# A head's segment interleaved by a literal list of steps instead of even spreads

### What is the reference?

```python
# attention, per head; only the selected keys count
logits = q @ k_sel.T * HEAD_DIM_A ** -0.5 - slope * dist
p = softmax(where(valid, logits, -inf)); o_a = (p @ v_sel) * silu(z_A)

# gated delta rule, per head, chunk by chunk
q, k = l2norm(q) * DK_B ** -0.5, l2norm(k)
decay = exp(gc[:, None] - gc[None, :])            # causal, gc = cumsum(g)
a_mat = strict(kb @ k.T * decay)                  # kb = k * beta
u, w = solve(a_mat + I, [v * beta, kb * exp(gc)]) # triangular
v_new = u - w @ S
o = (q * exp(gc)) @ S + (q @ k.T * decay) @ v_new
S = S * exp(gl) + kd.T @ v_new
o_b = rmsnorm(o, gnorm_w) * silu(z_B)
```

### What does the change do?

`segment_order` now returns one literal list, the same for every segment, filtered by which tracks exist there. The multiset of steps is the same, and each track keeps its steps; only their positions against each other differ. The semaphore waits are computed from the order, as before. The old order around t = 6 read `A_bias 6, A_logits2 6`, and around t = 7 `A_bias 7, A_logits2 7`, `N_unit` stood at levels 17 and 20, and `D_solve_sample` at level 23. The old order of the sample steps ran `D_turn 1, E_sample_turn 0, D_turn 2, A_bias 0, D_turn 3, E_sample_new 0, A_max 0, D_turn 4, E_sample_out 0`, and later `E_sample_back 0, D_gram 0, A_turn_p 0, N_turn 0, D_decay 2, A_bias 1, E_sample_back 1`.

```diff
--- before.py
+++ after.py
@@ -908,10 +908,35 @@
                 dve.wait_ge(acted, 6)
 
 
-def spread(steps, begin, end):
-
-    n = max(len(steps) - 1, 1)
-    return [(begin + (end - begin) * i / n, step) for i, step in enumerate(steps)]
+ORDER = """
+A_logits 0, N_tails 0, E_sample_state 0, D_keys 0, D_turn 0, D_turn 1, A_bias 0, A_max 0, D_turn 2, D_turn 3, E_sample_turn 0, D_turn 4,
+E_sample_new 0, D_decay 0, A_exp 0, D_decay 1, E_sample_out 0, D_gram 0, D_decay 2, A_logits 1, A_turn_p 0, D_gram 1, E_sample_back 0, N_turn 0,
+D_decay 3, A_bias 1, E_sample_back 1, N_turn 1, E_state 0, A_max 1, D_gram 2, E_read 1, A_values 0, N_turn 2, E_square 8, D_decay 4, N_turn 3,
+A_exp 1, A_scale 0, E_state 1, D_gram 3, D_decay 5, N_turn 4, D_gram 4, D_decay 6, E_read 2, A_logits 2, D_gram 5, N_turn 5, D_decay 7, D_gram 6,
+A_turn_p 1, A_bias 2, E_square 0, A_turn_o 0, A_max 2, D_decay 8, N_turn 6, A_values 1, A_exp 2, E_state 2, D_gram 7, D_gram 8, A_scale 1, A_logits 3,
+E_read 3, D_first 0, E_square 1, A_turn_p 2, E_state 3, D_first 1, D_first 2, N_turn 7, D_level 0, E_read 4, E_square 2, A_bias 3, A_turn_o 1,
+N_turn 8, D_level 1, D_level 2, D_level 3, E_state 4, D_level 4, E_read 5, E_square 3, A_max 3, D_level 5, A_values 2, E_state 5, A_exp 3, A_scale 2,
+A_logits 4, A_turn_p 3, A_bias 4, E_read 6, E_square 4, D_level 6, A_logits2 4, E_state 6, D_level 7, A_bias2 4, N_squares 0, E_read 7, E_square 5,
+D_level 8, D_level 9, A_turn_o 2, A_max 4, E_state 7, D_level 10, A_values 3, D_level 11, A_exp 4, N_sum 0, D_level 12, E_square 6, A_scale 3,
+A_logits 5, E_square 7, A_turn_p 4, A_bias 5, D_level 13, N_sum 1, A_logits2 5, D_level 14, A_turn_p2 4, D_level 15, A_bias2 5, D_level 16,
+A_turn_o 3, A_max 5, D_level 17, A_values 4, D_level 18, A_exp 5, N_norms 0, A_scale 4, A_logits 6, A_turn_p 5, A_bias 6, P_norms 0, D_level 19,
+A_logits2 6, D_level 20, A_turn_p2 5, P_out 0, A_bias2 6, A_turn_o 4, A_max 6, D_level 21, D_level 22, P_out 1, A_values 5, D_level 23, D_level 24,
+A_exp 6, N_unit 0, D_level 25, D_level 26, A_scale 5, P_out 2, A_logits 7, A_turn_p 6, A_bias 7, D_level 27, D_level 28, D_solve_sample 0,
+A_logits2 7, A_turn_p2 6, A_bias2 7, D_solve 0, A_turn_o 5, D_solve 1, D_solve 2, A_max 7, D_solve 3, A_values 6, A_exp 7, A_scale 6, A_turn_p 7,
+D_solve 4, D_solve 5, N_unit 1, A_turn_p2 7, A_turn_o 6, D_solve 6, D_solve 7, A_values 7, A_scale 7, A_turn_o 7
+"""
+
+
+def allowed(h, name):
+
+    if name[0] in "EP":
+        return h > 0
+    if name[0] == "U":
+        return h != H - 1
+    return h < H - 1 if name[0] == "N" else h < H
+
+
+STEPS = [(step.split()[0], int(step.split()[1])) for step in ORDER.split(",")]
 
 
 def segment_order(h):
@@ -919,45 +944,7 @@
 
 
 
-
-
-    track = []
-    if h < H:
-        grams = [("D_decay", 0)]
-        for t in range(1, TILES):
-            grams += [("D_decay", t), ("D_gram", t - 1)]
-        grams += [("D_gram", TILES - 1)]
-        levels = [("D_level", s) for s in range(len(LEVEL_STEPS) + LAG)]
-        track += [(62, ("D_solve_sample", 0))]
-        track += spread([("D_keys", 0)] + [("D_turn", i) for i in range(5)], 0, 8)
-        track += spread(grams, 9, 27) + spread([("D_first", g) for g in range(len(QUADS))], 27.5, 30)
-        track += spread(levels, 31, 68) + spread([("D_solve", t) for t in range(NT)], 69, 82)
-
-        def score(t):
-            return [("A_logits", t), ("A_bias", t), ("A_max", t), ("A_exp", t)]
-
-        def attend(t):
-            a = t + 1 if t + 1 < NT else None
-            a2 = a if t >= 3 else None
-            turn_o = t - 1 if t else None
-            turn_p2 = t if t >= 4 else None
-            steps = [("A_logits", a), ("A_turn_p", t), ("A_bias", a), ("A_logits2", a2), ("A_turn_p2", turn_p2), ("A_bias2", a2),
-                     ("A_turn_o", turn_o), ("A_max", a), ("A_values", t), ("A_exp", a), ("A_scale", t)]
-            return [step for step in steps if step[1] is not None]
-
-        track += spread(score(0), 3, 9) + spread(attend(0) + attend(1) + attend(2), 10, 36)
-        track += spread(sum([attend(t) for t in range(3, NT)], []) + [("A_turn_o", NT - 1)], 37, 83)
-        if h + 1 < H:
-            track += [(10, ("N_tails", 0))] + spread([("N_turn", t) for t in range(TILES)], 12, 33)
-            track += spread(NORMS, 38, 58)
-    if h:
-        sample = [("E_sample_state", 0), ("E_sample_turn", 0), ("E_sample_new", 0), ("E_sample_out", 0), ("E_sample_back", 0), ("E_sample_back", 1)]
-        states = [("E_state", 0)]
-        for t in range(1, NT):
-            states += [("E_read", t), ("E_square", t - 2 if t > 1 else NT), ("E_state", t)]
-        states += [("E_square", NT - 2), ("E_square", NT - 1)]
-        track += spread(sample, 2, 13) + spread(states, 14, 47) + spread(FINISH, 49, 60)
-    return [step for _, step in sorted(track, key=lambda item: item[0])]
+    return [step for step in STEPS if allowed(h, step[0])]
 
 
 QUADS = [(0, 4), (4, 8), (8, 9)]
```

### Where does the old version spend its time?

The page is one execution under the profiler, slowest core; times in us unless marked ns, Lnnn a source line. Parts: engine busy times, 40 slices in busy tenths (PEclk is TensorE's granted clock), DMA queues, the critical chain, the costliest instruction groups (busy, mean ns, idle before and its releaser), DMA issues. The chain is left out here.

```text
span 3110.6 us, 44001 instructions
## 1 busy us (share of the span) xinstructions
PE 2867.9 (92%) x16419; PEld 2571.1 (83%) x16419; DVE 1416.3 (46%) x2772; ACT 920.5 (30%) x1882; POOL 845.8 (27%) x604
## 2 busy tenths in 40 slices
PE   5999999999999999999999589999999885799997
PEld 4899889989899898989999477778887773487876
DVE  4000010093186886757530166666776652325253
ACT  6111111232322313221211344444444431223221
POOL 4222112112112121212112233323343310255553
PEclk9999889999999999999999799999999995699999
DMA  3222212212222121212122411121121103446553
GB/s 126 76 78 76 66 53 66 63 54 63 60 59 64 55 67 43 81 52 75 58 68 67 142 47 67 51 74 60 47 67 51 51 31 81 165 149 233 173 186 129
DMA packets 249330, 254.40 MB, mean 82 GB/s; under 512 B 35896, under 2 KB 199264, under 8 KB 247888
## 3 DMA queue, kind: packets, MB, share of 16 engines
q1 hardware_dynamic: 237836, 208.43, 22.4%
q10 hardware_dynamic: 11360, 44.23, 3.5%
HBM read 190.11 MB, written 62.51 MB: 81 GB/s over the span
## 5 line engine op out<-in xcount | busy, mean ns | idle before, releaser
L523 PE MATMUL bank<-hH,wL 128*128 128x384 f32 (+1 forms) x2544 | 853.5, 336 | 12.6 <-POOL wL L369 12.6
L524 PE MATMUL bank<-hL,wH 128*128 128x384 f32 (+1 forms) x2544 | 852.3, 335 | 0.0
L525 PE MATMUL bank<-hH,wH 128*128 128x384 f32 (+1 forms) x2544 | 852.2, 335 | 0.0
L369 POOL TENSOR_TENSOR wL<-raw,wH 128x512 fp32r<-128x512 f32 (+1 forms) x244 | 316.1, 1295 | 1327.8 <-ACT wH L385 1327.8
L523 PEld LDWEIGHTS bank<-hH,wL 128*128 128x128 f32 (+1 forms) x2544 | 478.1, 188 | 16.8 <-POOL wL L369 12.8
L524 PEld LDWEIGHTS bank<-hL,wH 128*128 128x128 f32 (+1 forms) x2544 | 478.1, 188 | 1.0
L525 PEld LDWEIGHTS bank<-hH,wH 128*128 128x128 f32 (+1 forms) x2544 | 478.0, 188 | 0.8
L385 ACT ACTIVATE wH<-raw 128x512 fp32r<-128x512 f32 (+1 forms) x244 | 153.9, 631 | 899.6 <-PE bank L525 776.2
L2051 POOL TENSOR_TENSOR owL<-oraw,owH 128x2048 fp32r<-128x2048 f32 x48 | 224.7, 4682 | 254.1 <-ACT owH L2073 254.1
L1214 POOL TENSOR_TENSOR Bm<-A,keep_level 128x512 f32<-128x512 f32 x168 | 181.7, 1111 | 277.2 <-PE big L1462 165.9
L2112 PE MATMUL ob<-owH,mL 128*128 128x512 f32 x576 | 225.8, 392 | 24.3 <-POOL owL L2051 24.3
(11 more groups left out here) (311 smaller groups left out, 4368.3 us busy)
## 6 DMA issues: line engine op xcount, KB each, us to landing
raw<-in_w_in SPq DMA_DIRECT2D x240, 256.0 KB, 2.8
oraw<-in_w_out SPq DMA_DIRECT2D x48, 1024.0 KB, 5.1
proj_scratch<-cbuf ACTq DMA_DIRECT2D x28, 576.0 KB, 2.8
proj_scratch<-region ACTq DMA_DIRECT2D x24, 576.0 KB, 3.1
y<-proj_scratch SPq DMA_DIRECT2D x24, 576.0 KB, 4.9
mraw<-mix_scratch SPq DMA_DIRECT2D x12, 768.0 KB, 5.2
x<-in_x_prompt SPq DMA_DIRECT2D x8, 1024.0 KB, 4.8
out_y_prompt<-yv ACTq DMA_DIRECT2D x16, 512.0 KB, 5.9
```

The lines of the kernel that those rows point to most:

```text
L369: pool.tensor_tensor(wL[c % 2][:, :, 0:width], raw[c][:, :, 0:width], wH[c % 2][:, :, 0:width].bitcast(F32), ALU.subtract).then_inc(low_re ...
L523: pe.matmul(o, low, hH[:, kk, tok], start=first, stop=False)
L524: pe.matmul(o, high, hL[:, kk, tok], start=False, stop=False)
L525: last = pe.matmul(o, high, hH[:, kk, tok], start=False, stop=end)
```

### How fast was the old version?

| what | value |
| --- | --- |
| median of 3 runs | 3113.92 us (3110.13 to 3118.19) |
| profiled execution, own time | 3112.3 us |
| its span | 3110.6 us |
| mean granted TensorE clock | 0.955 |
| TensorE matmul busy over the span | 2867.9 us (92%) |
| VectorE / ScalarE / GpSimd busy | 1416.3 / 920.5 / 845.8 us |

### Did it help?

The kernel now needs 1.4% less time.

The kernel with the list takes 3075.06 us (median of 4 runs, 3057.85 to 3077.34) against 3113.36 us for the kernel before, measured anew (median of 4). The ratio is 0.9864 with a 95% interval of [0.9825, 0.9902]: 38.3 us faster. The forecast was 3098 us, with a range of 3082 to 3113; the direction was right and the size was missed by more than a factor of two.

A forecast was written before the change was run, and what follows sets the result against it. TensorE was taken to bound the kernel; per segment 2.2 us at the logits bank plus 0.5 at the turn bank less 0.7 in sample steps gave 2.0, times eight 16 us: 3113.9 - 16 = 3098 us, range 3082 to 3113.

The forecast's parts named there:

- That TensorE bounds the loop and only its idle time can move: Head loop: TensorE busy 73.66 of 80 us, no instruction changes, so only 7.5 us idle per 95 us segment can move.
- 2.2 of the 3.1 us at the logits bank back: Logits matmul waiting for VectorE to empty the single bank: level steps put between recover 2.2 of 3.1 us per segment.
- 0.5 of 1.5 us at the turn bank back: Shared turn bank waiting for ScalarE's copy: parting some turns recovers 0.5 of 1.5 us per segment.
- 0.7 us lost in the sample steps: `E_sample_back 1` comes sooner after `E_sample_back 0`, and `E_sample_out` has two decay matmuls ahead: 0.7 us lost per segment.
- Times eight: Net gain of 2.0 us per segment, taken for all eight segments with attention and solve: 16 us.
- The first part offers little, as VectorE is nearly full there: First part of a segment: little more to gain, since VectorE is busy 7.75 of 8 us at the peak.
- The counter-case of 3126 us: VectorE delays sample chain and turns, `N_unit` the attention tail: 3.5 us new waits per segment; slower by over 0.3%: chance 0.09.

### Why the prediction had the direction and missed the size

The forecast was a gain of 16 us, 3098 us in all; measured were 38.3 us, 3075.06 us. A step of the forecast failed: that only TensorE's idle time can move. A segment lost 4.4 us, of which 2.9 us were idle time. The terms summed from that idle time were too small as well, 2.0 us against 2.8 us.

**The cause.** The gain comes from the second part of a segment, from the first level step on. With the list's order there alone the head loop took 789.5 us, against 830.2 us before and 793.5 us with the whole list; with the list's order in the first part alone it took 840.8 us, half of that loss at the joint of the two orders. The largest single piece is the logits bank. TensorE came to the second piece of logits while VectorE still had to do the update of the last level step (0.68 us) and the add that empties the bank (0.68 us). It waited 3.1 us per segment; with the list no such wait is listed. Moving only these three TensorE steps behind one level or solve step in the old order took the loop from 830.2 to 813.6 us and an inner segment (between the first of the eight and the last full one) from 95.7 to 93.8 us, and putting them back in the list took the loop from 793.5 to 812.4 us and the segment from 91.3 to 94.0 us. So this one adjacency is worth 16.6 to 18.9 us of the loop's 36.7, about half. The other half is placed in the second part by the runs and named below from the waits that changed, but no run took those apart one by one.

**That TensorE bounds the loop and only its idle time can move.** The first half was right: moving those three steps in the old order took 2.1 us of TensorE's waits away and shortened the segment by 1.9 us, and putting them back in the list added 2.3 us of waits and lengthened it by 2.7 us. The second half was the step that failed in kind. Idle time fell by 2.9 us per segment, but the segment by 4.4. The other 1.5 us are counted as busy. The trace shows part of the reason: matmuls of 128 columns of one group start 0.11 us apart and are shown 0.275 us long, so in a chain 0.165 us of each lie under the next, and before a wait they do not. A wait thus costs about 0.165 us more than its idle row says, as an estimate from these durations. There were 13 named waits per segment before and 9 after, which makes 0.7 us. In the list with the second pieces of logits put back, three more waits with 2.3 us of idle cost 2.66 us, an excess of 0.12 us each.

The starts of the matmuls, which do not depend on modelled ends, account for the rest. Between waits they follow each other at a fixed distance, 0.11 us for 128 columns, 0.22 us for 256 and 0.43 us for 512. What an inner segment has beyond these distances is 12.5 us before and 8.1 us after: the whole 4.4 us. Of these 2.9 us are idle rows, 0.7 us is that excess of the waits that went, and 0.8 us are stops of under 0.15 us, which no row of waits lists: 3.2 us per segment before, 2.5 us after. Most of that stood ahead of the attention's value matmuls, with seven short stops of 1.0 us in all before and two of 0.1 us after. Their weight loads show it too, over five segments before and then after:

```profile
L1402 PEld LDWEIGHTS big<-keep_vN,PT 128*128 128x128 f32 x360 | 43.3, 191 | 3.8 <-issue 2.1 <-ACT PT L1257 1.6
```

```profile
L1389 PEld LDWEIGHTS big<-keep_vN,PT 128*128 128x128 f32 x360 | 43.4, 192 | 0.4
```

The Trainium skill, "TensorE: Matmul & The Clock Gate", section "Step-by-step: what each phase is for", says that the drain of one matmul overlaps the fill of the next, which is why a lone matmul costs more than one in a stream. The trace's 0.11 us spacing against a modelled length of 0.275 us agrees with it.

**2.2 of the 3.1 us at the logits bank back.** The mechanism was right and the term too small: all 3.1 us went. The level steps put between were priced at several matmuls of 0.275 us; their starts are 0.11 us apart, so a step of twelve takes about 1.3 us (an estimate from that spacing) and just about covers the update and the add, 1.4 us. The place was told wrongly, as the pieces of logits for t = 6 and 7. The long waits stand at t = 5 (1.38 us) and t = 6 (1.48 us), and t = 7 is worth only 0.23 us. At t = 5 the old list has `P_norms` between the two steps, and `P_norms` has no part on TensorE, so for TensorE they were adjacent too.

**0.5 of 1.5 us at the turn bank back,** the PSUM bank that the transposes share. Mechanism right, sized too small: the wait for ScalarE's copies of P fell from 1.5 to 0.3 us per segment, with the copies of the inputs risen from 0.2 to 0.4 us, 1.0 us net.

**0.7 us lost in the sample steps.** Right in sum, 0.65 us, and not in its parts, so the sum is luck. The second sample product got a new wait of 0.8 us, for the mask that GpSimd builds and not for VectorE; `E_state 0` waits 0.1 us longer; and `E_sample_out`, thought to lose, gained 0.2 us.

**Terms left out.** The kernel also lost 0.4 us net at the state reads and 0.6 us at the attention's transposes, waits that stood in the trace before and had no term in the forecast. Against them stand 1.1 us new at `D_first 2`, directly behind `D_first 1`, and 0.5 us at the last transpose of the attention output. Named waits fell by 2.8 us per segment where 2.0 were forecast.

**Times eight.** The first segment, which has no state track, gained 7.6 us, not 4.4. Among its waits the one for the first normalised keys fell from 9.1 to 7.7 us and one of 1.3 us for the copy of the tails went; why is not shown. The last full segment gained 3.0 us, and would have gained 3.8 us but for the 3.4 us at 1.2 GHz in it, an estimate from its first part, which takes 28.8 us there and 28.0 us in the trace with the same first part and no such stretch. With six times 4.37 us, less 0.2 us in the last head's state alone, that makes the 36.7 us.

**The first part offers little, as VectorE is nearly full there.** The forecast read 7.75 of 8 us at the peak; over the whole first part VectorE is busy 22.0 of 29.3 us. That it gained nothing was right. It became 0.7 us slower, taking the part without `E_read 4` (28.94 us in the old order, 29.67 us in the list). That VectorE's load is why was not shown: with the transposes of `D_first 2` put one turn later in the list the first part did get 0.3 us shorter.

**The counter-case of 3126 us,** in which the closer sample chain and the later `N_unit` outweigh the gain, is close to what the list's first part does alone: 3125.0 us, with 0.7 us at the second sample product and 1.1 us at `D_first 2`. The nearness is luck, since that kernel leaves `N_unit` where it was and loses 0.75 us per segment at the joint of the two orders. It did not come about, since the second part gave far more back: alone it shortens the loop by 40.7 us, and the first part alone lengthens it by 10.6 us. Moving `N_unit 1` and `N_sum 1` alone in the old order did cost 0.85 us per segment, with a median of 3116.4 us against 3112.4 us and an interval that includes no change.

### What carries over to other kernels?

Where several engines walk one interleaved list, read adjacency for each engine by itself: drop the steps in which the engine has no part, and look for places where a step and the one that frees its bank are neighbours. Between them must lie more of the waiting engine's own work than the releasing engine's queue takes, here one matrix update and one add, 1.4 us, not the add alone. One level step, about 1.3 us, was just enough here. Price every named wait in the stretch that changes, and add something for each wait that goes (0.12 to 0.16 us here), because the idle row is less than its cost. Check such a reading by the distances between the starts of the matmuls, which also show stops too short to be listed. And try the parts of such a list apart: with its first part left in the old order a segment was 0.7 us shorter still.

### What did the runs show of the hardware?

Order alone moved TensorE's busy time: the same weight loads (385.85 and 385.69 us in five segments) went with 438.75 and 431.12 us of matmul busy time. Of the 7.6 us, at most 1.6 us can be missing records, going by the idle time that no row names (25.3 us less 23.7 us). With the transposes of `D_first 2` one turn later in the list no record is missing, and five segments have 433.12 us.

Segments of one trace repeat to within 0.05 us (95.70 to 95.72 us in six inner segments), while whole runs of one kernel differ by up to 32 us (3065.52 us at granted clock 0.964 to 3097.06 us at 0.953 in the list with the logits steps put back, 3095.16 us at 0.962 to 3122.86 us at 0.954 in the old order with vector steps moved). The profiled executions had 0.952 to 0.956, and none of the runs at 0.957 or more was profiled, so where in the kernel the clock is higher in those is open. One trace shows a place where it can be: with the list in the second part only, TensorE ran at 1.2 GHz behind the loop from 2578.6 to 2605.9 us and again from 2623.0 to 2646.9 us, and at 2.4 GHz between, where the other traces have one stretch of 78.5 us at 1.2 GHz. What lies behind the loop took 503.9 us there against 513.9 us with the full list.
